# Values of the differential heads as float32r halves by key block, rotation by tables that hold the scale, weighting on ScalarE

### What does this kernel compute?

```python
def apply_partial_rope(t, cos, sin):          # the first 16 of 64 channels turn
    x1, x2 = t[..., :8], t[..., 8:16]
    rot = jnp.concatenate([x1 * c - x2 * s, x2 * c + x1 * s], axis=-1)
    return jnp.concatenate([rot, t[..., 16:]], axis=-1)

def diff_attention(x, w_qkv, w_o, lq1, lk1, lq2, lk2, subln_g, lambda_init):
    qkv = x @ w_qkv                           # q, k: 8 heads x 2 x 64; v: 8 heads x 128
    q = apply_partial_rope(q, cos, sin) * (HEAD_DIM ** -0.5)
    k = apply_partial_rope(k, cos, sin)
    lam = exp(sum(lq1 * lk1)) - exp(sum(lq2 * lk2)) + lambda_init
    # for each block of 128 queries:
    s = jnp.einsum('bqhcd,bkhcd->bhcqk', q_i, k)
    p = jax.nn.softmax(jnp.where(mask, s, -jnp.inf), axis=-1)
    a = p[:, :, 0] - lam * p[:, :, 1]
    o = jnp.einsum('bhqk,bkhe->bqhe', a, v)
    return (rmsnorm(o, subln_g) * (1.0 - lambda_init)).reshape(B, S, V_WIDTH) @ w_o
```

### What does the change do?

The transposed weights lie grouped by key block, as high and low float32r halves (ScalarE writes the high one, VectorE the low one by a subtraction), and the values of a head are one group of matmuls after the last transposes, three passes for each key block, over all later queries at once. The head's own values become halves on ScalarE and GpSimd. The cosine and sine tables are multiplied once by the row scale; a rotation is then one multiplication and a shuffle on VectorE, both read from PSUM, and a multiplication and an addition on GpSimd. The weighting of the second softmax moves from VectorE to ScalarE, in place. The lists of VectorE, ScalarE and TensorE are put in another order. `passes` issues the three matmuls for one block; `drow` and `dcross` lie in space that yh and yl do not use yet.

```diff
@@ -139,6 +141,12 @@
         early = ExitStack()
         with early:
             tapw = sb("tapw", [P, KB, SHIFTS, TAP_GROUPS, 32], F32, early)
+        early = ExitStack()
+        with early:
+            sb("_y0", [P, KB - 2, T], F32, early)
+            drow = sb("drow", [P, 2, T], F32, early)
+            sb("_y1", [P, KB - 2, T], F32, early)
+            dcross = sb("dcross", [P, 2, T], F32, early)
         yh, yl = sb("yh", [P, KB, T], F32R), sb("yl", [P, KB, T], F32R)
         raw = sb("raw", [P, RING, D])
         whi, wlo = sb("whi", [P, RING, D], F32R), sb("wlo", [P, RING, D], F32R)
...
@@ -205,9 +213,21 @@
         A.update(arena(t3=(2, T), ub=(2, T + PAD), u4=(3, SHIFTS, COPY), cv=(KB, T), mu=(T,), s1=(T,)))
-        A.update(arena(dv=(TB, D), draw=(2, T), dsh=(2, T), dq=(2, 2, T), vh=(2, TB, P), ex=(2, 2, T),
-                       da=(2, T), aT=(1280,), dot=(T,), nm=(2, 2), sm=(2, 2), rc=(2, 2),
-                       r1=(2, 1)))
+        A.update(arena(dv=(TB, D), dq=(2, 2, T), vh=(TB, P, F32R), vl=(TB, P, F32R), ex=(2, 2, T), da=(2, T),
+                       aT=(2 * AT + 2 * P, F32R), sinq=(T,), nm=(2, 2), sm=(2, 2), rc=(2, 2), r1=(2, 1)))
+
+        def turned(part, u):
+
+            at = part * AT + u * P
+            return A["aT"][:, at:at + (u + 1) * 3 * P].rearrange("p (b c) -> p b c", b=u + 1)[:, :, 0:P]
+
+        def turned_bank(u):
+
+            return 2 if u == TB - 1 else TURN
+
...
@@ -682,10 +702,27 @@
                                        bias=A["nm"][:, p, c:c + 1], accum_out=A["sm"][:, p, c:c + 1])\
                            .then_inc(s("da_exp"), 1)
+                def scale(e, u):
+                    n, p, kv = 4 * e + u, u % 2, (u + 1) * P
+                    act.wait_ge(s("da_r1"), i * 8 + (n + 1))
+                    act.activation(A["ex"][:, p, 1, 0:kv], A["ex"][:, p, 1, 0:kv], ACT.Copy, scale=A["r1"][:, p])\
+                       .then_inc(s("da_t"), 1)
+
                 def copy_T(e, u):
-                    n, kv, at = 4 * e + u, (u + 1) * P, P * u * (u + 1) // 2
-                    act.wait_ge(s("da_T"), i * 8 + (n + 1))
-                    act.activation(A["aT"][:, at:at + kv], ps[:, 6, 0:kv], ACT.Copy).then_inc(s("da_aT"), 1)
+                    act.wait_ge(s("da_T"), i * 8 + (4 * e + u + 1))
+                    act.activation(turned(0, u), turned_in(u), ACT.Copy).then_inc(s("da_aT"), 1)
+
+                def stage(e):
+
+                    act.wait_ge(s("da_o"), i * 2 + e + CREDIT)
+                    act.wait_ge(evac_done, T_DA)
+                    act.activation(A["vh"][:], A["dv"][:, :, bass.ds(i * 256 + e * 128, P)], ACT.Copy).then_inc(s("da_vhh"), 1)
+
+                def stage_last():
+
+                    act.wait_ge(s("da_qn"), 2 * DA_HEADS + CREDIT)
+                    act.activation(yh[:, KB - 1].rearrange("p (t c) -> p t c", t=TB), A["dv"][:, :, D - P:D], ACT.Copy)\
+                       .then_inc(s("da_vhh"), 1)
                 def out_square(e):
                     act.wait_ge(s("da_o"), i * 2 + (e + 1) + CREDIT)
@@ -700,25 +737,33 @@
                 def out_hi(done, q):
                     act.wait_ge(s("da_ot"), done + CREDIT)
-                    act.activation(block_of(yh, q), A["dot"][:], ACT.Copy, scale=1.0 - LAMBDA_INIT)\
+                    act.activation(block_of(yh, q), sq[:, 1], ACT.Copy, scale=1.0 - LAMBDA_INIT)\
                        .then_inc(yh_ready, 1)
                 act.preload_act_table_set(LN_EXP)
                 for e in (0, 1):
+                    if fill or e == 0:
+                        stage(e)
                     exps(e, 0)
                     if e or before:
                         out_rms(i * 2 + e)
+                    scale(e, 0)
                     exps(e, 1)
-                    copy_T(e, 0)
                     if e or before:
                         out_hi(i * 2 + e, i * 2 + (e - 1))
+                    if not fill and e == 0:
+                        stage_last()
+                    scale(e, 1)
+                    copy_T(e, 0)
                     exps(e, 2)
+                    scale(e, 2)
                     if fill:
                         split_hi(Tile(T_DA + 4 + 2 * e, i))
                     elif e:
                         split_hi(Tile(T_DO + 1))
                     copy_T(e, 1)
                     exps(e, 3)
+                    scale(e, 3)
                     copy_T(e, 2)
                     copy_T(e, 3)
                     out_square(e)
...
@@ -1275,6 +1320,10 @@
                     dve.tensor_scalar(A["dv"][:, t, 512 * r:512 * r + 512], ps[:, 4 * (1 - r) + t], rcol[:, t:t + 1], None,
                                       ALU.mult).then_inc(evac_done, 1)
                 split_lo(Tile(T_DV + 4 * r + 3))
+            dve.scalar_tensor_tensor(A["sinq"][:], cst("sin"), 64 ** -0.5, rrow[:], ALU.mult, ALU.mult).then_inc(s("da_trig"), 1)
+            dve.wait_ge(s("da_trig"), 1)
+            for name in ("sin", "cos"):
+                dve.tensor_tensor(cst(name), cst(name), rrow[:], ALU.mult).then_inc(s("da_trig"), 1)
             swap = [d ^ 8 if d < 16 else d for d in range(32)]
             def rope(c, t, done, split=True):
...
@@ -1282,13 +1331,11 @@
                 dve.wait_ge(tile_done, t.count)
                 if not isinstance(done, int) or done > 2:
                     dve.wait_ge(s("da_qn"), done - 2 + CREDIT)
-                dve.scalar_tensor_tensor(A["draw"][:, c], ps[:, c], 1.0 if c else 64 ** -0.5, rrow[:], ALU.mult,
-                                         ALU.mult).then_inc(evac_done, 1)
+                straight, crossed = drow[:, c], dcross[:, c]
+                dve.wait_ge(s("da_trig"), 3)
+                dve.scalar_tensor_tensor(straight, ps[:, c], 1.0 if c else 64 ** -0.5, cst("cos"), ALU.mult, ALU.mult)
                 dve.wait_ge(s("lam_ready"), 1)
-                dve.wait_ge(evac_done, t.count)
-                dve.stream_shuffle(A["dsh"][:, c], A["draw"][:, c], swap).then_inc(s("da_sh"), 1)
-                dve.wait_ge(s("da_sh"), done)
-                dve.tensor_tensor(A["dsh"][:, c], A["dsh"][:, c], cst("sin"), ALU.mult).then_inc(s("da_shs"), 1)
+                dve.stream_shuffle(crossed, ps[:, c], swap).then_inc(evac_done, 1)
                 if split:
                     split_lo(t)
...
@@ -1307,32 +1354,38 @@
                     dve.reduce_max(A["nm"][:, p], ps[:, 2 + 2 * p:4 + 2 * p, 0:kv], AX.X, negate=True)\
                        .then_inc(s("da_max"), 1)
-                def combine(e, u):
-
-                    n, p, kv = 4 * e + u, u % 2, (u + 1) * P
-                    done = i * 8 + (n + 1)
+                def inverse(e, u):
+
+                    n, p = 4 * e + u, u % 2
                     dve.wait_ge(s("da_exp"), i * 16 + 2 * (n + 1) + CREDIT)
                     dve.reciprocal(A["rc"][:, p], A["sm"][:, p]).then_inc(s("da_rcp"), 1)
-                    dve.wait_ge(s("da_rcp"), done)
+                    dve.wait_ge(s("da_rcp"), i * 8 + (n + 1))
                     dve.tensor_tensor(A["r1"][:, p], A["rc"][:, p, 1:2], nlam[:], ALU.mult).then_inc(s("da_r1"), 1)
-                    dve.wait_ge(s("da_r1"), done)
-                    dve.tensor_scalar(acc[:, 0:kv], A["ex"][:, p, 1, 0:kv], A["r1"][:, p], None, ALU.mult)\
-                       .then_inc(s("da_t"), 1)
-                    dve.wait_ge(s("da_t"), done)
+
+                def combine(e, u):
+
+                    n, p, kv = 4 * e + u, u % 2, (u + 1) * P
+                    dve.wait_ge(s("da_t"), i * 8 + (n + 1))
                     if u >= 2:
                         dve.wait_ge(s("da_T"), i * 8 + (n - 1))
                     dve.scalar_tensor_tensor(A["da"][:, p, 0:kv], A["ex"][:, p, 0, 0:kv], A["rc"][:, p, 0:1],
-                                             acc[:, 0:kv], ALU.mult, ALU.add).then_inc(s("da_a"), 1)
+                                             A["ex"][:, p, 1, 0:kv], ALU.mult, ALU.add).then_inc(s("da_a"), 1)
+
+                def turned_lo(e, u):
+
+                    dve.wait_ge(s("da_aT"), i * 8 + (4 * e + u + 1))
+                    dve.tensor_tensor(turned(1, u), turned_in(u), turned(0, u).bitcast(F32), ALU.subtract)\
+                       .then_inc(s("da_al"), 1)
                 def out(done):
                     dve.wait_ge(s("da_rr"), done + CREDIT)
-                    dve.scalar_tensor_tensor(A["dot"][:], ps[:, 7], col("subln"), lnb[:], ALU.mult, ALU.mult)\
+                    dve.scalar_tensor_tensor(sq[:, 1], ps[:, 7], col("subln"), lnb[:], ALU.mult, ALU.mult)\
                        .then_inc(s("da_ot"), 1)
                 def out_lo(done, q):
                     dve.wait_ge(s("da_ot"), done + CREDIT)
                     dve.wait_ge(yh_ready, done + Y0["da"])
-                    dve.scalar_tensor_tensor(block_of(yl, q), A["dot"][:], 1.0 - LAMBDA_INIT,
+                    dve.scalar_tensor_tensor(block_of(yl, q), sq[:, 1], 1.0 - LAMBDA_INIT,
```

(170 more changed lines are left out.)

### Where does the old version spend its time?

How to read it: one execution, slowest core, us unless ns; L and a number is a source line. 1 busy time by engine, 2 the same in 40 slices (tenths; PEclk the granted TensorE clock), 3 DMA queues, 4 the chain that set the end, 5 groups by cost and what they waited for, 6 DMA issues and landing times.

```text
span 2331.4 us, 28966 instructions
## 1 busy us (share of the span) xinstructions
PE 2303.4 (99%) x10614; PEld 1846.1 (79%) x10614; DVE 1282.1 (55%) x1665; ACT 817.3 (35%) x1113; POOL 95.8 (4%) x82
## 2 busy tenths in 40 slices
PE   9999999999999999999999999999999999999999
PEld 8766888888865788888887777888887887888886
DVE  5454543444689744444547867554456665654553
ACT  5376432322413532322334555222224223322222
POOL 0000000000000000000004311000001001000002
PEclk9999999999999999999999999999999999999999
DMA  5210323332464233232332112333322322323321
GB/s 198 82 45 28 100 92 98 99 100 92 162 177 116 66 97 99 91 103 95 104 104 64 55 45 73 110 99 96 98 95 64 117 93 78 109 90 100 99 91 54
DMA packets 64791, 220.05 MB, mean 94 GB/s; under 512 B 8576, under 2 KB 8960, under 8 KB 64448
## 3 DMA queue, kind: packets, MB, share of 16 engines
q1 hardware_dynamic: 64704, 218.85, 29.6%
HBM read 208.62 MB, written 2.10 MB: 90 GB/s over the span
## 4 chain that ended last, share of the span: by engine, by line
PE 93%; DVE 3%; ACT 2%; issue 1%; DMA 0%; POOL 0%; SPq 0%; DVEq 0%; ACTq 0%; POOLq 0%
PE ps L1573 85%; PE ps L1835 1%; PE ps L2036 1%; PE ps L2062 1%; PE ps L1943 1%; DVE cv L1139 1%; PE ps L1817 0%; DVE wlo L825 0%; PE ps L2052 0%; PE ps L2041 0%; PE ps L1850 0%; ACT whi L367 0%; ACT sl L516 0%; PE ps L2069 0%; ACT sl L514 0%
## 5 line engine op out<-in xcount | busy, mean ns | idle before, releaser
L1573 PE MATMUL ps<-xh,whi 128*128 128x512 f32 x1764 | 698.3, 396 | 2.9 <-DVE wlo L886 1.1
L1573 PE MATMUL ps<-xh,wlo 128*128 128x512 f32 x1764 | 688.1, 390 | 0.0
L1573 PE MATMUL ps<-xl,whi 128*128 128x512 f32 x1764 | 687.8, 390 | 0.0
L825 DVE TENSOR_TENSOR wlo<-raw,whi 128x1024 fp32r<-128x1024 f32 x380 | 473.7, 1247 | 242.8 <-ACT whi L367 233.4
L367 ACT ACTIVATE whi<-raw 128x1024 fp32r<-128x1024 f32 x380 | 398.9, 1051 | 493.7 <-PE ps L1573 491.9
L1573 PE MATMUL ps<-yh,whi 128*128 128x512 f32 x1116 | 436.8, 391 | 2.3 <-DVE yl L999 1.4
L1573 PE MATMUL ps<-yh,wlo 128*128 128x512 f32 x1116 | 434.8, 390 | 0.0
L1573 PE MATMUL ps<-yl,whi 128*128 128x512 f32 x1116 | 434.6, 389 | 0.0
L1573 PEld LDWEIGHTS ps<-xh,whi 128*128 128x128 f32 x1764 | 332.0, 188 | 82.0 <-issue 7.7
L1573 PEld LDWEIGHTS ps<-xl,whi 128*128 128x128 f32 x1764 | 332.0, 188 | 70.6 <-issue 3.8
L1573 PEld LDWEIGHTS ps<-xh,wlo 128*128 128x128 f32 x1764 | 331.7, 188 | 69.7
(11 more groups left out here) (247 smaller groups left out, 1833.2 us busy)
## 6 DMA issues: line engine op xcount, KB each, us to landing
raw<-stream SPq DMA_DIRECT2D x380, 512.0 KB, 3.5
u<-ub SPq DMA_DIRECT2D x118, 67.0 KB, 2.3
tapw<-taps SPq DMA_DIRECT2D x1, 3584.0 KB, 11.6
h<-x_t SPq DMA_DIRECT2D x8, 256.0 KB, 6.0
raw<-stream SPq DMA_DIRECT2D x8, 256.0 KB, 6.1
out_t<-h SPq DMA_DIRECT2D x8, 256.0 KB, 2.0
const<-consts SPq DMA_DIRECT2D x1, 1089.0 KB, 8.8
vec<-vecs SPq DMA_DIRECT2D x1, 180.0 KB, 8.6
```

What stands on the lines that cost most here:

```text
L825: dve.tensor_tensor(wlo[:, a.slot], raw[:, a.slot], whi[:, a.slot].bitcast(F32), ALU.subtract)\
L1573: mm = pe.matmul(out, lhs, rhs, start=first and n == 0, stop=last and n == 2)
```

### What were the times without the change?

| | before |
|---|---|
| time, median of 3 | 2332.28 us |
| profiled execution | 2333.2 us, span 2331.4 us |
| TensorE busy, whole span | 2303.4 us (99%) |
| heads, 1236 to 1400 us: TensorE busy | 162.36 of 164.00 us |
| the same: VectorE, ScalarE, GpSimd busy | 125.58, 85.68, 43.06 us |
| granted TensorE clock in that stretch | 1.00 of full speed |

### What was predicted before the run?

In the differential heads TensorE looked only just full, with a loop through all engines close behind that the change lengthens; eight heads at 1.2 to 1.4 us add 10 us, giving 2342 us, range 2327 to 2351.

### Did it help?

Change in run time: +0.37%.

The changed kernel takes 2341.65 us (median of six runs, 2340.42 to 2343.20), the kernel before 2332.32 us: a ratio of 1.0037, 95% interval 1.0026 to 1.0048. It is slower by 9.3 us. The profiled execution took 2341.42 us, its span is 2339.6 us.

What follows compares the result with a forecast made beforehand.

Steps and rivals of the forecast that it cites:

- The tail of a head: From last transposes to next head: transposes 0.70, copy 0.60, subtraction, values 1.9, together about 4.0 us, 1.6 more per head.
- about even: VectorE before a head's last transposes: rotation loses an operation, last combination comes behind a 1.22 us weight split; no net change.
- strongest rival: Differential heads: last combination some 2 us earlier, loop hidden, TensorE's saving counts: 2325 us; faster by over 0.2% had 0.17.
- will stand there for over a microsecond: TensorE before a head's last transposes: two key steps fewer to do there, so it waits over 1 us.
- TensorE's saving: A head's values: 20 float32 instructions, some 2.5 us, become 12, about 1.9; about 5 us over eight heads were TensorE the only limit.
- The wait of 0.45 us before the change: At a head's end TensorE was said to wait 0.45 us already for VectorE's combination of the last query block.

### Why the time was forecast rightly, and which terms were not

**The main cause.** The change made the kernel 9.3 us slower mainly because it puts the eviction, the low-half subtraction and all value matmuls of a head in a row behind the last transposes. From those transposes to the next head's scores it took 2.44 us before and 4.10 us after; of these 1.66 us more, 0.81 were won back ahead of the transposes, which leaves 0.85 for that head, and 0.89 was measured on average. A head is a loop through all engines: scores, row maximum, exponentials, combination, transposes, values, square, weight split, and the next head's row maximum. With the values alone put back, in float32 and per query block, the first seven heads fell from 145.13 to 138.42 us (138.90 before the change), and the kernel took 2335.56 us. With, in addition, VectorE's copy of one early output block set ahead of a weight split in the last head it took 2332.86 us, 0.9998 of the kernel before (0.9988 to 1.0007). Within that interval this is the whole loss, in two parts.

**The forecast of 2342 us met 2341.65 us, partly by luck.** It put 1.6 us more at the end of a head, nothing ahead of that, and then took 1.2 to 1.4 us as likely, without a term for the difference; times eight heads that made 10 us. That unexplained 0.2 to 0.4 us stood where 0.8 us were measured. Term by term:

- *The tail of a head*: forecast at 4.0 us in place of 2.44, 1.6 us more per head. Measured 4.10 us, 1.66 more. This term held, and so did its parts: transposes to copy 0.66 us, copy 0.60, subtraction 0.69, values 2.06.
- *Ahead of the last transposes, "about even"*: this failed. The last combination was done 1.37 us earlier in the head (16.09 us after its first scores instead of 17.46), and the transposes came 0.81 us earlier (16.71 instead of 17.52). The rotation lost an operation, and the weight split at the head's start took 1.31 us instead of 1.78; how much each gave was not measured apart. So a head lost 0.89 us and not 1.2 to 1.4. The forecast's strongest rival (2325 us, with the combination some 2 us earlier and the loop still hidden) was nearer as to the combination; the longer end outweighed it.
- *TensorE "will stand there for over a microsecond"* ahead of the last transposes: it waited 1.04 us, but for a reason that the forecast missed. The last transposes write another bank than those before them, yet the wait for the third block's low half was kept for them, and VectorE does that subtraction only after the last combination. With this wait loosened TensorE waited 0.48 us there (0.71 from matmul to transposes, less the 0.23 of an ordinary step), and the kernel took 2337.20 us, 4.5 us less. About half of the loss can thus be removed without touching the values; it is a part of the longer loop, not a second loss beside it.
- *Missed: the last head.* The forecast counted it like the others. There is no rotation in it, and most of its extra 1.80 us come from another wait: 2.00 us of TensorE (0.76 before) on the copy of an early output block, which stands behind a split that waits for ScalarE, busy with a weighting. With the values put back it still took 1.39 us more than before the change; with the copy moved as well, 0.54 less.
- *TensorE's saving*: 20 instructions became 12, and the time went from 2.53 us (0.59 for the first six, 1.94 for the rest) to 2.06, near the estimated 1.9. The forecast's own prices, 0.23 us for the widest and 0.11 for the narrowest with the two between spaced evenly, add up to 2.04. The saving was worth nothing, as forecast. The test of that: with a key step left out of the projections, 4.2 us of TensorE's work, the seven heads took 145.07 us, the same.
- *The wait of 0.45 us before the change* was misread: it is the idle time of the weight loads, and TensorE's matmuls lost about 0.2 us there. In the sum it enters only the price of that rival, which adds up to 2324 us from its own terms (2332.3 less about 5 less eight waits) and not 2325; either lies below the stated range, which began at 2327.

**The weighting on ScalarE is not the main cause.** Put back on VectorE, with all else as changed, the kernel took 2352.83 us, 11.2 more: in this order of the lists the move pays. It does have a part in the last head, which took 24.16 us instead of 25.13 with the weighting back on VectorE, as the wait on the copy fell from 2.00 to 0.64 us.

**What stays open.** Setting the combinations earlier on VectorE and ScalarE while keeping the grouped values did not win the time back (2343.44 us): one wait moved, others on the same loop grew. Whether another order would let the grouped values break even was not tried. Nor do the runs separate the grouping from the halves: the subtraction that only the halves need is 0.69 of the 4.10 us behind the last transposes, but neither grouped values in float32 nor halves per query block were run. Putting the values back also took 14.9 us of VectorE's work out of the seven heads (86.82 us instead of 101.71). That load alone does not explain the loss, for before the change VectorE had 111.64 us to do there in a shorter time; but the subtractions at the earlier blocks were not tested apart from those at the last.

TensorE's matmuls count as busy for 94.5% of the changed stretch (137.22 of 145.13 us), which reads like an engine at its limit. The Trainium skill, page "Perfetto Trace Analysis", section "Identifying the Most-Contended Engine", says that matmul busy time is not a good measure of how close TensorE is to its roofline. No run here shows how close that is; what this case adds is that the share does not tell either whether TensorE sets the pace: 4.2 us less of its work left the stretch as long as it was.

### What carries over to other kernels?

When an engine looks full, find the loop that its neighbours close around it, and count what stands between the last input of one round and the first work of the next; work saved on the full engine is worth nothing if it was the work that hid that path. Grouping matmuls into fewer, wider ones moves all of them behind the last operand, so price the tail first. A wait that was right for one shared buffer should be looked at again for each buffer when a second one comes in, and removing waits one by one where TensorE shows them is no substitute for shortening the loop.

### What did the runs show of the hardware?

The weight split on VectorE (128x1024, two inputs in SBUF) takes 1.23 us with GpSimd idle. At the start of a head it took 1.78 us in the kernel before, 1.30 to 1.40 in the changed one, and 2.21 with the combinations set earlier. VectorE and GpSimd, kernel before (first fence) and changed kernel (second):

```profile
1299.29 1.78 DVE L825 TENSOR_TENSOR wlo<-raw,whi 128x1024 fp32r<-128x1024 f32 x1 [0.72 <-ACT whi L367]
...
1298.72 1.27 POOL L1547 TENSOR_TENSOR dq<-dq,dsh 128x512 f32<-128x512 f32 x1 [0.69 <-DVE dsh L1291]
1299.94 1.61 POOL L1535 COPY vh<-dv 128x512 f32 x1
```

```profile
1302.06 1.40 DVE L870 TENSOR_TENSOR wlo<-raw,whi 128x1024 fp32r<-128x1024 f32 x1 [2.20 <-ACT whi L387]
...
1301.10 1.27 POOL L1614 TENSOR_TENSOR dq<-drow,dcross 128x512 f32<-128x512 f32 x1
1302.72 1.89 POOL L1600 TENSOR_TENSOR vl<-dv,vh 128x512 fp32r<-128x512 f32 x1 [0.35 <-ACT vh L719]
```

The split's extra time goes with how long the GpSimd operation that was already running still ran, and not with all of the overlap. That rest was 0.31, 0.70 and 1.13 us (changed, before, combinations earlier), and the split took 0.17, 0.55 and 0.98 us over 1.23. The GpSimd operation that starts while the split runs is the one that gives way: the subtraction, 1.29 us alone, took 1.89 us with 0.74 of the split still to run and 2.28 with 1.13; the copy of the kernel before, 0.60 us alone, took 1.61 with 1.13. So whichever of the two started first kept its pace, and the other lost nearly the time that the first still needed. The Trainium skill, page "SBUF — State Buffer", section "Who interferes with whom", says that a VectorE instruction with two SBUF inputs contends with a GpSimd instruction that reads SBUF; the trace agrees, with 1.23 us alone against 2.21 overlapped.
